# Decoder layer on eight cores: the next block's mixing and cross-attention moved within the FFN 2 loop, branch and memory output weights in fewer transfers

## The chip, the cores and the metric

The kernel runs on the 8 cores of one Trainium2 chip (trn2), the same program on each with its own part of the tokens. The metric is device time in microseconds of the slowest core; lower is better.

## What is computed

One decoder layer over a prompt (2 x 8192 tokens) and a sample group (128 x 8 tokens), model width 1024. Cut to what matters here:

```
h = h + 1/2 * SwiGLU_1(rms(h))                    FFN 1, width 2816
q_A, k_A, v_A, q_B, k_B, v_B, g_a, g_b = split(rms(h) @ W_in)
o_A = window attention; outs, lses = 3 dilated attentions
wts = softmax(stack(lses), axis=0)
o_b = sum(wts[..., None] * stack(outs), axis=0)   "mixing"
h = h + (sigmoid(g_a) * (o_a @ W_a) + sigmoid(g_b) * (o_b @ W_b)) @ w_out
h = h + cross_attn(h, mem_k, mem_v)               4 heads, 256 memory rows
h = h + 1/2 * SwiGLU_2(rms(h))                    FFN 2, width 2816
y = rms_final(h)
```

## The kernel before, in words

Each core owns 2176 tokens: 16 tiles of 128 prompt tokens and one tile of sample tokens. A planner (`Kernel.plan`) writes one list of steps in Python; each engine walks the same list and emits the instructions of the kinds that concern it, so the order of the list is the order of every engine's queue. PSUM's 8 banks are handed out by `Plan.take` in least-recently-used order, which fixes when a matmul has to wait for a bank to be emptied.

The last stage (`plan3`) works on four blocks, c0 to c3, of four tiles each (c3 has five, with the sample tile). FFN 2 of block c is a loop of 22 items (`plan_gu`, names `gu2`): an item is 16 matmuls of 128x512 into two banks (L1411), a tanh on ScalarE (L1624) and two VectorE operations (L1769, L1775). After it come six steps of the down projection (L1431). Into the 22 items of block c, `chain_at(nxt, f)` sets the chain of block c+1 for item number f; the numbers -4 to -1 are run before item 0:

- `ml`: SyncE loads the stored attention results of a tile, the three dilated outputs (L2863, `ob_d`) and the window output (L2864, `oa_d`).
- `mx`: the mixing of a tile on VectorE. Part 0 is a minimum and a difference (L2714, L2716), for which it waits for the tile's `ob_d` to land; ScalarE then takes an exponential (L2643). Part 1 is nine operations from L2719 to L2735.
- `ot`: TensorE transposes the mixed tile (L2627, 6 matmuls), ScalarE or VectorE copies it out (L2649, L2741).
- `br`: the branch projections, two steps of 6 matmuls at a time (L2562), each followed by three VectorE operations (L2760, L2762, L2770). The gates were computed earlier and lie in DRAM (`gl` loads them).
- `rows` with `out` and with `mo`: the output projections of the mixer and of the memory attention, two halves each (L2585; VectorE adds at L2779).
- `nq`, `mq`, `cross`: the norm, the query projection (L2599) and the attention over the memory rows, scores L1521, transposes L1547, values L1581, last transposes L2635. Block c3 has also four units with the cached memory of the samples (L2150, L2152, L2192, L2202).
- `plan_final`, `plan_ys` in items 0 and 1: the final norm of the block before (L1753 on VectorE) and its store to `y` by GpSimd's queue; the stored tile's slot is then free for `plan_load3`, which loads the tiles of the next block (`hs`, L2063).

Block c0's own chain runs before all this without an FFN loop, between gate projections of c2 and c3 (L2542).

Weights pass through a ring of three slots of 8 KB per partition. `Plan.job` numbers the transfers; number i uses slot i mod 3. SyncE issues transfer i+2 when its list reaches the step of transfer i (`sp_ahead`, L2051), and first waits until transfer i-1, which held that slot, has been used up. SyncE's queue is in order, so a wait in it holds every transfer behind it:

```
def sp_ahead(self, e, job):
    while self.sp_at < min(job.i + NW - job.lag, len(self.pl.jobs)):
        ...
            self.w_free(e, j)
```

A `gu2` transfer (1 MB) serves two items; a `br` transfer (384 KB) two steps `br`; a `mo` transfer (512 KB) one half. In an earlier stage GpSimd casts the late weights to bf16 scratch in DRAM, one transfer at a time in the order of the list `late` (`plan_pw`).

In this text a loop is named by the block whose FFN 2 it is: the loop of c0 carries the chain of c1, and so on; the loop of c3 carries none. Item f is the f-th of the 22, from 0.

Of the kernel before, what the change touches and what calls it, by code (L numbers as in the profile page):

```python
# [12 lines left out]
D = 1024  # L13
# [23 lines left out]
class Plan:  # L37
# [57 lines left out]
    def close_jobs(self):  # L95
        for j in self.jobs:
# [7 lines left out]
           "gate": (4, 4096), "br": (4, 1536), "out": (2, 4096), "mq": (1, 4096), "mk": (1, 4096), "mv": (1, 4096), "mo": (2, 2048)}  # L104


class Kernel:
# [979 lines left out]
    def plan_br(self, b, j):  # L1087
        s = self.step("br")
        s.b, s.j = b, j
        if j % 2 == 0:  # L1090
            b.brjob = self.pl.job("br", j // 2, 1536)
        s.job = b.brjob
        s.a, s.g = self.pl.take(), self.pl.take()
        s.tail = self.pl.take() if b.TB > 512 else None
        s.last = s.tail or s.g
        if j % 2:
            s.job.done = (self.full[s.last.i], s.last.k)
        s.mm = self.pl.nth("mm")
        b.br.append(s)

    def plan_rows(self, b, half, name, kc):

        s = self.step("rows")
        s.b, s.half, s.name, s.kc = b, half, name, kc
        s.job = self.pl.job(name, half, kc * 512)
        s.fills = [self.pl.take() for _ in b.tiles]
        s.job.done = (self.full[s.fills[-1].i], s.fills[-1].k)
        for t, f in zip(b.tiles, s.fills):
            t.down[half] = f
# [86 lines left out]
    def chain_at(self, b, f):  # L1196
# [3 lines left out]
        if f == 7 and not first:  # L1200
            self.plan_load3(b)
        if f == -4 and not first:
            self.plan_gl(b, (0, 1, 2))
        for x in range(nt):
            p = x if b.c == 3 else x + 1
            if f == -4:
                self.plan_ml(b, x)
                b.ml[x] = self.mls[-1]
            if f == p:
                self.plan_mx(b.ml[x], 0)  # L1210
            if f == p + 1:
                self.plan_mx(b.ml[x], 1)
            if f == p + 3:
                self.plan_ot(b.ml[x], b, x)
        for j in range(0, 8, 2):
            if f == 8 + j // 2:
                self.plan_br(b, j)
                self.plan_br(b, j + 1)
                if b.c == 3 and j == 0:
                    self.plan_gl(b, (3, 4))  # L1220
        if f == 12:
            if b.c == 3:
                for s in range(4):
                    self.plan_cl(s)
            self.plan_rows(b, 0, "out", 8)
        if f == 13:
            self.plan_rows(b, 1, "out", 8)
            b.rout = b.tiles[-1].down[1]
            if b.c == 3:
                for s in range(8):  # L1230
                    self.plan_cl(s, True)
        for x in range(nt):
            if f == 14 + x // 2:
                self.plan_nc(b.nq[x])
        for x in range(nt):
            if f == 13 + x // 2:
                self.plan_nq(b, x)
        for x in range(nt):
            if f == 13 + x // 2:
                self.plan_nb(b.nq[x])  # L1240
        if f == 16:
            for j in range(4):
                self.plan_mq(b, j)
        for x in range(12 if b.c == 3 else 8):
            if f == min(21, 17 + x // 2):
# [1304 lines left out]
    def pe_br(self, e, s):  # L2550
        b = s.b
        if s.j % 2 == 0:
# [4 lines left out]
        wv = self.wslot[s.job.slot][:, 0:1536].rearrange("p (k c) -> p k c", k=6)  # L2557
# [15 lines left out]
    def pe_rows(self, e, s):  # L2573
        self.wjob(e, s.job)
        act = self.m if s.name == "out" else self.omT
        if s.name == "out":
# [4 lines left out]
        wv = self.wslot[s.job.slot][:, 0:s.kc * 512].rearrange("p (k c) -> p k c", k=s.kc)  # L2581
# [391 lines left out]
def make_in_maps(inp):  # L2973
# [13 lines left out]
    for g in range(2):  # L2987
# [7 lines left out]
        "w_gate": _pairs(gate[:, 0:D], gate[:, D:2 * D], 256), "w_br": _tiles(np.concatenate([ba, bb], 0), 256),  # L2995
        "w_out": _tiles(f("w_out")[0], 512), "w_mq": _tiles(f("w_mem_q")[0], 512), "w_mk": _tiles(f("w_mem_k")[0], 512),
        "w_mv": _tiles(f("w_mem_v")[0], 512), "w_mo": _tiles(f("w_mem_o")[0], 512),
# [68 lines left out]
```

## Time and profile before

| | us |
|---|---|
| median of 3 runs | 2818.8 (2810.95 to 3072.93) |
| the profiled execution, its own time | 2803.0 |
| its span, slowest core (core 5) | 2801.4 |
| spans of the eight cores | 2777.5 to 2801.4 |
| TensorE busy in the span | 2347.1 (84%) |
| VectorE, ScalarE, GpSimd busy | 1209.4, 920.5, 391.6 |
| last stage, loops of c0, c1, c2 | 1987.7 to 2642.3 from the span's start |

The span runs from the first to the last instruction of the slowest core; 1.6 us of the execution's time lie outside it. Busy shares are averages over stages with different limits, so they say little of one loop; a loop is read from its own stretch.

### The profile page before, as it was taken

To read this page: it belongs to the slowest core of one execution; us is meant where nothing else is said; L and a number is where in the kernel's file an instruction comes from. 1 tells how busy PE (TensorE), PEld (TensorE's weight loads), DVE (VectorE), ACT (ScalarE), POOL (GpSimd) and SP (SyncE) were. 2 spreads that over 40 slices of the span, in tenths; PEclk is the share of its full clock that TensorE was granted. 3 is DMA by queue.
4 is the path that set the end of the run, shared out by engine and by line. 5 is a ranking of instruction groups with operands and counts; after the bars stand their busy time and mean duration, and the time that the engine had idled before them with its cause. 6 is when DMAs were issued, how large, how long until landed. Compare 5 with 4: busy or idle time off the path is not lost.

```text
span 2801.4 us, 45351 instructions; the slowest of 8 cores (2777.5 to 2801.4 us)
## 1 busy us (share of the span) xinstructions
PE 2347.1 (84%) x13976; PEld 1167.4 (42%) x13976; DVE 1209.4 (43%) x2452; ACT 920.5 (33%) x2194; POOL 391.6 (14%) x798
## 2 busy tenths in 40 slices
PE   4998955798698798898688998778888898797997
PEld 2554422344244344344344543334334344344453
DVE  3432422354255345455345433443553643654442
ACT  2110311343244245244234437944212122124221
POOL 1000201111111111111334421121000100000101
PEclk9999988899799899999899999889899999998999
DMA  7557789657655854844976856342633633643432
GB/s 187 127 140 183 226 150 185 191 164 151 171 181 146 178 196 137 202 152 133 175 190 137 174 175 221 133 156 98 213 132 114 224 128 121 236 155 117 156 125 103
DMA packets 104453, 454.11 MB, mean 162 GB/s; under 512 B 21280, under 2 KB 34208, under 8 KB 72192
## 3 DMA queue, kind: packets, MB, share of 16 engines
q1 hardware_dynamic: 69056, 323.36, 34.1%
q0 software_dynamic: 35168, 127.85, 24.2%
q8 instruction: 125, 2.05, 0.3%
q14 instruction: 104, 0.85, 0.1%
HBM read 468.73 MB, written 102.31 MB: 204 GB/s over the span
## 4 chain that ended last, share of the span: by engine, by line
PE 60%; DMA 16%; DVE 7%; issue 7%; ACT 7%; POOL 2%; DVEq 0%; ACTq 0%; POOLq 0%; SPq 0%
PE ps L1411 22%; PE ps L1431 16%; DMA arena<-wscr 4%; PE ps L1447 4%; PE ps L2585 3%; DMA ob_d<-arena 3%; DMA o_kv<-arena 2%; ACT arena L1711 2%; PE ps L2542 2%; DMA arena<-cdk 1%; PE ps L1418 1%; PE ps L1397 1%; DVE arena L1873 1%; DMA o_mem<-arena 1%; DVE arena L1753 1%
## 5 line engine op out<-in xcount | busy, mean ns | idle before, releaser
L1411 PE MATMUL ps<-arena 128*128 128x512 bf16 x4224 | 988.8, 392 | 87.6 <-DMA arena<-wscr 55.7
L1411 PEld LDWEIGHTS ps<-arena 128*128 128x128 bf16 x4224 | 416.2, 101 | 583.8 <-issue 154.4
L1431 PE MATMUL ps<-arena 128*128 128x512 bf16 x2200 | 487.1, 381 | 7.4 <-DMA arena<-w_d 5.6
L1769 DVE SCALAR_TENSOR_TENSOR arena<-arena,ps 128x512 f32<-128x512 f32 x264 | 181.4, 687 | 520.0 <-ACT arena L1624 519.9
L1624 ACT ACTIVATE arena<-ps 128x512 f32<-128x512 f32 x264 | 158.2, 600 | 523.2 <-PE ps L1411 515.8
L1431 PEld LDWEIGHTS ps<-arena 128*128 128x128 bf16 x2200 | 213.1, 98 | 260.8 <-issue 15.1
L1711 ACT ACTIVATE arena<-ps,arena 128x256 bf16<-128x256 f32 x384 | 176.7, 474 | 230.0 <-DVE arena L1873 229.8
L1753 DVE SCALAR_TENSOR_TENSOR arena<-arena 128x1024 bf16<-128x1024 f32 (+1 forms) x136 | 173.6, 1280 | 120.9 <-POOL arena L1958 93.8
L1611 ACT ACTIVATE arena<-arena 128x1024 bf16<-128x1024 f32 x136 | 143.2, 1054 | 242.3 <-DVE arena L1787 85.4
L1775 DVE TENSOR_TENSOR arena<-ps,arena 128x512 bf16<-128x512 f32 x264 | 182.2, 690 | 67.4 <-PE ps L1411 57.6
L1956 POOL TENSOR_SCALAR arena<-arena 128x1 f32<-128x1 f32 x136 | 31.1, 229 | 1272.4 <-ACT arena L1611 1268.9
L1447 PE MATMUL ps<-arena 128*128 128x512 bf16 (+1 forms) x680 | 173.9, 408 | 23.8 <-DMA arena<-wscr 12.3
L1873 DVE TENSOR_REDUCE arena<-ps 128x2 f32<-128x512 f32 x192 | 123.2, 685 | 111.4 <-PE ps L1533 71.7
L1787 DVE SCALAR_TENSOR_TENSOR arena<-ps,arena 128x512 f32<-128x512 f32 x100 | 67.6, 689 | 160.7 <-PE ps L1431 159.7
L1397 PE MATMUL ps<-arena 128*128 128x128 bf16 x952 | 73.9, 225 | 62.4 <-DVE arena L1753 62.4
L1617 ACT ACTIVATE arena<-ps 128x1024 bf16<-128x1024 bf16 x59 | 60.5, 1025 | 190.2 <-PE ps L1397 189.9
L1447 PEld LDWEIGHTS ps<-arena 128*128 128x128 bf16 x680 | 67.6, 104 | 100.9 <-issue 45.0
L2542 PE MATMUL ps<-arena 128*128 128x512 bf16 x384 | 95.5, 401 | 10.9 <-ACT arena L1711 8.1
L1397 PEld LDWEIGHTS ps<-arena 128*128 128x128 bf16 x952 | 63.0, 101 | 85.7 <-issue 67.3
L1958 POOL TENSOR_TENSOR arena<-arena 128x1 f32<-128x1 f32 x136 | 93.8, 690 | 20.8 <-POOL arena L1956 2.7
L2585 PE MATMUL ps<-arena 128*128 128x512 bf16 x408 | 93.2, 388 | 3.8 <-DMA arena<-wscrcmo 2.6
L1760 DVE COPY arena<-ps 128x1024 bf16<-128x1024 bf16 x60 | 41.1, 685 | 110.5 <-PE ps L1397 110.5
(218 smaller groups left out, 2309.9 us busy)
## 6 DMA issues: line engine op xcount, KB each, us to landing
arena<-wscr SPq DMA_DIRECT2D x109, 1024.0 KB, 6.7
arena<-wscrcgu SPq DMA_DIRECT2D x44, 1024.0 KB, 5.9
wscr<-arena SPq DMA_DIRECT2D x20, 1024.0 KB, 7.1
arena<-wscrcgate SPq DMA_DIRECT2D x16, 1024.0 KB, 7.4
arena<-wscrcd SPq DMA_DIRECT2D x16, 1024.0 KB, 5.0
arena<-hs SPq DMA_DIRECT2D x30, 512.0 KB, 7.1
arena<-w_gu POOLq DMA_DIRECT2D x11, 1024.0 KB, 9.0
wscrcgu<-w_gu POOLq DMA_DIRECT2D x11, 1024.0 KB, 11.3
```

Of the source, the lines that this page charges most:

```text
L1397: ins = e.transpose(out=self.psb(f)[:, k * 128:(k + 1) * 128], in_=u[:, k * 128:(k + 1) * 128], identity=self.identb)
L1411: ins = e.matmul(self.ps[f.i][:, 0:512], lhsT=wv[:, w, k, col], rhs=s.b.uTf[:, k, 0:512], start=(k == 0), stop=(k == 7))
L1431: ins = e.matmul(self.ps[f.i][:, :], lhsT=s.b.hT[:, s.f0 + k, x * 128:(x + 1) * 128], rhs=wv[:, k, :], start=(s.part == 0 and k == 0), sto ...
L1447: ins = e.matmul(self.ps[f.i][:, 0:nw], lhsT=self.uTm[:, k, n.col:n.col + 128], rhs=wv[:, k, :], start=(k == 0), stop=(k == 7))
L1624: e.activation(out=t[:, 0:512], in_=self.ps[s.g.i][:, :], func=AF.Tanh, scale=0.5).then_inc(self.free[s.g.i], 1)
L1711: ins = e.activation(out=P[:, h * 256:(h + 1) * 256], in_=self.ps[f.i][:, (h % 2) * 256:(h % 2) * 256 + 256], func=AF.Exp, bias=ost[:, k, ...
L1753: e.scalar_tensor_tensor(out=self.x[n.t.slot] if n.gain == GFINAL else self.u[n.i % 2], in0=self.x[n.t.slot], scalar=self.rs[:, n.i % 8:n. ...
L1769: e.scalar_tensor_tensor(out=t[:, 0:512], in0=t[:, 0:512], scalar=1.0, in1=self.ps[g.i][:, :], op0=ALU.add, op1=ALU.mult).then_inc(self.fr ...
L1775: e.tensor_tensor(out=s.b.hT[:, s.f, 0:512], in0=self.ps[u.i][:, :], in1=t[:, 0:512], op=ALU.mult).then_inc(self.free[u.i], 1)
L1873: e.tensor_reduce(out=out, in_=self.ps[f.i][:, :].rearrange("p (h k) -> p h k", h=2), axis=AX.X, op=ALU.max, negate=True).then_inc(self.s_ ...
L2542: ins = e.matmul(self.ps[f.i][:, :], lhsT=wv[:, s.w, k, col], rhs=b.uTp[:, k, 0:512], start=(k == 0), stop=(k == 7))
L2585: ins = e.matmul(self.ps[f.i][:, :], lhsT=act[:, k, x * 128:(x + 1) * 128], rhs=wv[:, k, :], start=(k == 0), stop=(k == s.kc - 1))
```

## The change

Three things are edited.

1. In the chain of c1, c2 and c3 the mixing comes earlier: part 0 of tile x stood at item x+1 and part 1 at x+2, and now they stand at x-1 and x (in c3, before: x and x+1). The transposes of c1 and c2 come one item sooner, at x+3; so do the branch steps (items 7 to 10, before 8 to 11), the mixer's output rows, the norm and the query projection. c3 keeps its places for these. The loads of the next block's tiles stand at item 5 instead of 7.
2. The cross-attention's steps begin at item 16 instead of 17. c1 and c2 spread eight steps over items 16 to 20 (before 17 to 20), c3 twelve steps over 16 to 21, two each (before the last four all at 21). c3's query projection stays at item 16.
3. The branch weights come in two transfers of 768 KB instead of four of 384 KB, and the memory output weights in one of 1 MB instead of two of 512 KB; this holds for all four blocks. The list `late` has 27 entries instead of 30.

```diff
-           "gate": (4, 4096), "br": (4, 1536), ... "mo": (2, 2048)}
+           "gate": (4, 4096), "br": (2, 3072), ... "mo": (1, 4096)}
@@ plan_br
-        if j % 2 == 0:
-            b.brjob = self.pl.job("br", j // 2, 1536)
+        if j % 4 == 0:
+            b.brjob = self.pl.job("br", j // 4, 3072)
-        if j % 2:
+        if j % 4 == 3:
             s.job.done = (self.full[s.last.i], s.last.k)
@@ plan_rows
-        s.job = self.pl.job(name, half, kc * 512)
+        if name == "out" or half == 0:
+            b.rjob = self.pl.job(name, half, 4096)
+        s.job = b.rjob
@@ chain_at
+        lead = 0 if first else 1
-        if f == 7 and not first:
+        if f == 5 and not first:
             self.plan_load3(b)
-            p = x if b.c == 3 else x + 1
+            p = x if b.c == 3 else x + 1 - lead
-            if f == p:
+            if f == p - lead:
                 self.plan_mx(b.ml[x], 0)
-            if f == p + 1:
+            if f == p + 1 - lead:
                 self.plan_mx(b.ml[x], 1)
             if f == p + 3:
                 self.plan_ot(b.ml[x], b, x)
-            if f == 8 + j // 2:
+            if f == 8 + j // 2 - (1 if lead and b.c < 3 else 0):
                 self.plan_br(b, j)
-        if f == 12:
+        after = f + (1 if lead and b.c < 3 else 0)
+        if after == 12:
...
-            if f == min(21, 17 + x // 2):
+            if f == (17 + x // 2 if first else 16 + x * 5 // (10 if b.c == 3 else 8)):
                 self.plan_cross(b, x)
@@ pe_br
-        wv = self.wslot[s.job.slot][:, 0:1536].rearrange("p (k c) -> p k c", k=6)
+        wv = self.wslot[s.job.slot][:, s.j // 2 % 2 * 1536:s.j // 2 % 2 * 1536 + 1536].rearrange("p (k c) -> p k c", k=6)
```

The new lines push the line numbers of the changed kernel up by 5 or 6 (L1769 is its L1774, L2714 its L2720).

VectorE at the start of the loop of c1, from the last copy of the down projection's norms: L1769 and L1775 are an item, L1753 x2 two final norms, L2714 and L2716 part 0 of a tile's mixing, L2719 to L2735 its part 1. Before:

```order
L1760 COPY arena<-ps 128x8x128
L1769 SCALAR_TENSOR_TENSOR arena<-arena,ps 128x512
L1775 TENSOR_TENSOR arena<-ps,arena 128x512
L1753 SCALAR_TENSOR_TENSOR arena<-arena 128x1024 x2
L1769 SCALAR_TENSOR_TENSOR arena<-arena,ps 128x512
L1775 TENSOR_TENSOR arena<-ps,arena 128x512
L1753 SCALAR_TENSOR_TENSOR arena<-arena 128x1024 x2
L2714 TENSOR_REDUCE arena<-arena 128x4
L2716 TENSOR_TENSOR arena<-arena 128x12
L1769 SCALAR_TENSOR_TENSOR arena<-arena,ps 128x512
```

The same place in the changed kernel, where L2720 and L2722 are part 0, L1774 and L1780 an item, and part 1 begins at L2725:

```order
L1765 COPY arena<-ps 128x8x128
L2720 TENSOR_REDUCE arena<-arena 128x4
L2722 TENSOR_TENSOR arena<-arena 128x12
L1774 SCALAR_TENSOR_TENSOR arena<-arena,ps 128x512
L1780 TENSOR_TENSOR arena<-ps,arena 128x512
L1758 SCALAR_TENSOR_TENSOR arena<-arena 128x1024 x2
L2725 TENSOR_TENSOR arena<-arena 128x12
L2727 TENSOR_REDUCE arena<-arena 128x4
L2729 RECIPROCAL arena<-arena 128x4
L2731 TENSOR_TENSOR arena<-arena 128x12
```

Part 0 of the first tile now stands ahead of item 0, and its part 1 behind item 0; before, they stood behind items 1 and 2.

TensorE in the same loop, from its start: an item is x16 (L1411), an `ot` x6 (L2627), two branch steps x12 (L2562). Before:

```order
L1411 MATMUL ps<-arena 128x512 x80
L2627 MATMUL ps<-arena 128x128 x6
L1411 MATMUL ps<-arena 128x512 x16
L2627 MATMUL ps<-arena 128x128 x6
L1411 MATMUL ps<-arena 128x512 x16
L2627 MATMUL ps<-arena 128x128 x6
L1411 MATMUL ps<-arena 128x512 x16
L2627 MATMUL ps<-arena 128x128 x6
L1411 MATMUL ps<-arena 128x512 x16
L2562 MATMUL ps<-arena 128x512 x12
```

In the changed kernel:

```order
L1416 MATMUL ps<-arena 128x512 x64
L2633 MATMUL ps<-arena 128x128 x6
L1416 MATMUL ps<-arena 128x512 x16
L2633 MATMUL ps<-arena 128x128 x6
L1416 MATMUL ps<-arena 128x512 x16
L2633 MATMUL ps<-arena 128x128 x6
L1416 MATMUL ps<-arena 128x512 x16
L2633 MATMUL ps<-arena 128x128 x6
L1416 MATMUL ps<-arena 128x512 x16
L2567 MATMUL ps<-arena 128x512 x12
```

Each transpose stands one item sooner, and so does the first pair of branch steps.

SyncE's queue in the loop of c1, from behind the `oa_d` loads to the first `out` weights. Before:

```order
L2051 DMA arena<-wscrcgu 128x4096 x3
L2051 DMA arena<-wscrcbr 128x1536
L2063 DMA arena<-hs 128x1024 x4
L2051 DMA arena<-wscrcbr 128x1536
L2051 DMA arena<-wscrcgu 128x4096
L2051 DMA arena<-wscrcbr 128x1536 x2
L2051 DMA arena<-wscrcgu 128x4096
L2051 DMA arena<-wscrcout 128x4096 x2
```

In the changed kernel:

```order
L2056 DMA arena<-wscrcgu 128x4096 x2
L2056 DMA arena<-wscrcbr 128x3072
L2068 DMA arena<-hs 128x1024 x4
L2056 DMA arena<-wscrcgu 128x4096
L2056 DMA arena<-wscrcbr 128x3072
L2056 DMA arena<-wscrcgu 128x4096
L2056 DMA arena<-wscrcout 128x4096
L2056 DMA arena<-wscrcgu 128x4096
```

One `gu2` transfer that stood ahead of the four `hs` loads now stands behind them, and no two branch transfers stand between `gu2` transfers.

## Rows read from the trace of the kernel before

**Rows 1.** Busy time by stretch, core 5: length, PE, PEld, DVE, ACT, POOL, PEclk, DMA share, GB/s

```profile
1987.70:2184.20 196.50, 175.77 (x889) 82.75 (x890) 96.26 (x168) 43.21 (x91) 7.83 (x16) 0.94 0.39 133
2184.20:2385.60 201.40, 175.25 (x888) 82.75 (x889) 101.24 (x172) 46.41 (x98) 14.82 (x28) 0.94 0.45 157
2385.60:2642.30 256.70, 215.34 (x1251) 107.66 (x1252) 133.69 (x253) 65.62 (x138) 15.82 (x32) 0.95 0.47 162
```

**Rows 2.** TensorE alone by stretch: length, busy, granted clock, DMA share, GB/s

```profile
2242.00:2248.30 6.30, 6.27 (x17) 0.57 0.19 68
```

**Rows 3.** Who waited for whom, 1987.7 to 2642.3: us in total, times, longest

```profile
PE ps L1411 <- DMA arena<-wscrcgu: 24.3, 8, 4.7
...
PE ps L2627 <- DVE arena L2735: 18.2, 10, 4.7
```

**Rows 4.** TensorE in order of time, loop of c1: start, us, ..., [idle before <-releaser]

```profile
2228.91 2.75 PE L2562 MATMUL ps<-arena 128*128 128x512 bf16 x12
2231.50 3.62 PE L1411 MATMUL ps<-arena 128*128 128x512 bf16 x16
2234.96 2.75 PE L2562 MATMUL ps<-arena 128*128 128x512 bf16 x12
2242.03 6.23 PE L1411 MATMUL ps<-arena 128*128 128x512 bf16 x16 [4.32 <-DMA arena<-wscrcgu]
...
2259.52 3.61 PE L1411 MATMUL ps<-arena 128*128 128x512 bf16 x16 [2.63 <-DMA arena<-wscrcgu]
```

**Rows 5.** SyncE's queue in order of time, loop of c1

```profile
2235.25 0.32 SPq L2051 DMA_DIRECT2D arena<-wscrcgu  x1
2235.71 2.44 SPq L2051 DMA_DIRECT2D arena<-wscrcbr  x2
```

**Rows 6.** TensorE, loops of c1 and c2: late gate-up weights and late mixing

```profile
2202.82 5.30 PE L1411 MATMUL ps<-arena 128*128 128x512 bf16 x16 [4.69 <-DMA arena<-wscrcgu]
...
2223.47 0.80 PE L2627 MATMUL ps<-arena 128*128 128x128 bf16 x6 [2.21 <-DVE arena L2735]
...
2404.27 0.74 PE L2627 MATMUL ps<-arena 128*128 128x128 bf16 x6 [4.68 <-DVE arena L2735]
```

**Rows 7.** TensorE, memory output rows of c0

```profile
1964.47 5.08 PE L2585 MATMUL ps<-arena 128*128 128x512 bf16 x16 [2.61 <-DMA arena<-wscrcmo]
```

**Rows 8.** VectorE in order of time, loop of c1

```profile
2186.84 0.69 DVE L1769 SCALAR_TENSOR_TENSOR arena<-arena,ps 128x512 f32<-128x512 f32 x1 [2.94 <-ACT arena L1624]
...
2192.20 0.68 DVE L1769 SCALAR_TENSOR_TENSOR arena<-arena,ps 128x512 f32<-128x512 f32 x1
...
2197.59 0.17 DVE L2714 TENSOR_REDUCE arena<-arena 128x4 f32<-128x12 f32 x1
...
2198.98 0.69 DVE L1769 SCALAR_TENSOR_TENSOR arena<-arena,ps 128x512 f32<-128x512 f32 x1 [0.94 <-ACT arena L1624]
...
2205.15 0.69 DVE L1769 SCALAR_TENSOR_TENSOR arena<-arena,ps 128x512 f32<-128x512 f32 x1 [0.94 <-ACT arena L1624]
```

**Rows 9.** The first dilated-output load of the loop of c1

```profile
L2863 SPq DMA_DIRECT2D arena<-ob_d x1: 428/428/428, 2179.4 to 2179.4; - x1
...
DMA to landing us min/median/max: 12.6/12.6/12.6
```

**Rows 10.** VectorE alone, loop of c2, item 8 and its branch pair: length, busy (instructions)

```profile
2432.80:2440.05 7.25, 6.33 (x13) 1.00 0.00 0
```

**Rows 11.** TensorE, cross-attention: c0, the loop of c0, the loop of c2

```profile
1934.40 0.65 PE L1521 MATMUL ps<-arena 128*128 128x256 bf16 x4 [1.16 <-ACT arena L2680]
...
2132.44 0.38 PE L2635 MATMUL ps<-arena 128*128 128x128 bf16 x4 [1.33 <-DVE arena L2799]
...
2583.54 1.89 PE L2192 MATMUL ps<-arena 128*128 128x512 bf16 x8 [1.42 <-ACT arena L1728]
```

**Rows 12.** DMA issues, 2160 to 2230: count, KB each, median us to landing

```profile
y<-arena POOLq DMA_DIRECT2D x4, 512.0 KB, 10.6
...
arena<-wscrcbr SPq DMA_DIRECT2D x2, 384.0 KB, 3.1
```

More of the change, by code:

```diff
@@ L103 @@
 WSHAPES = {"gu1": (11, 4096), "d1": (6, 4096), "gu2": (11, 4096), "d2": (6, 4096), "in": (4, 4096), "hkv": (1, 4096), "ha": (1, 2048),
-           "gate": (4, 4096), "br": (4, 1536), "out": (2, 4096), "mq": (1, 4096), "mk": (1, 4096), "mv": (1, 4096), "mo": (2, 2048)}
+           "gate": (4, 4096), "br": (2, 3072), "out": (2, 4096), "mq": (1, 4096), "mk": (1, 4096), "mv": (1, 4096), "mo": (1, 4096)}
 class Kernel:
@@ L1104, in plan_rows @@
         s.b, s.half, s.name, s.kc = b, half, name, kc
-        s.job = self.pl.job(name, half, kc * 512)
+        if name == "out" or half == 0:
+            b.rjob = self.pl.job(name, half, 4096)
+        s.job = b.rjob
         s.fills = [self.pl.take() for _ in b.tiles]
-        s.job.done = (self.full[s.fills[-1].i], s.fills[-1].k)
+        if name == "out" or half == 1:
+            s.job.done = (self.full[s.fills[-1].i], s.fills[-1].k)
         for t, f in zip(b.tiles, s.fills):
@@ L1225, in chain_at @@
             self.plan_rows(b, 0, "out", 8)
-        if f == 13:
+        if after == 13:
             self.plan_rows(b, 1, "out", 8)
@@ L1232, in chain_at @@
         for x in range(nt):
-            if f == 14 + x // 2:
+            if after == 14 + x // 2:
                 self.plan_nc(b.nq[x])
         for x in range(nt):
-            if f == 13 + x // 2:
+            if after == 13 + x // 2:
                 self.plan_nq(b, x)
         for x in range(nt):
-            if f == 13 + x // 2:
+            if after == 13 + x // 2:
                 self.plan_nb(b.nq[x])
-        if f == 16:
+        if after == 16:
             for j in range(4):
@@ L2551, in pe_br @@
         b = s.b
-        if s.j % 2 == 0:
+        if s.j % 4 == 0:
             self.wjob(e, s.job)
@@ L2575, in pe_rows @@
         act = self.m if s.name == "out" else self.omT
+        c0 = s.half * 2048 if s.name == "mo" else 0
         if s.name == "out":
@@ L2580, in pe_rows @@
                 e.wait_ge(self.free[u.mt.i], u.mt.fr)
-        wv = self.wslot[s.job.slot][:, 0:s.kc * 512].rearrange("p (k c) -> p k c", k=s.kc)
+        wv = self.wslot[s.job.slot][:, c0:c0 + s.kc * 512].rearrange("p (k c) -> p k c", k=s.kc)
         for x, f in enumerate(s.fills):
```

4 lines of the change are left out of this document (2 added, 2 removed).

## The prediction

> **What bounds the kernel now.** I read the page first for the span, 2801.4 us on core 5 (the table of times). Then the busy time by stretch, one stretch for each FFN 2 loop that carries a chain [rows 1]: TensorE is busy 175.8 of 196.5 us in the loop of c0, 175.3 of 201.4 in that of c1 and 215.3 of 256.7 in that of c2. It is the bound in all three, and 20.7, 26.1 and 41.4 us without it are all that a better order could give there. Some busy time is slow too: right behind a wait the granted clock of one item is 0.57 of full speed, so most of it ran at the lower of the two levels (1.2 of 2.4 GHz) [rows 2]. Then the waits between engines [rows 3]: TensorE waits 24.3 us in 8 pieces for gate-up weights, and 18.2 us in 10 pieces, ahead of the transposes, for the mixing on VectorE. These two the change aims at. Last the engines in order of time, to see what each wait hangs on.
>
> **Weights.** In the loop of c1 [rows 4] two branch steps take 2.59 us from start to start and an item 3.46 us, and then the item that begins a new weight pair idles 4.32 us. Its transfer was issued at 2235.25, with two branch transfers right behind it [rows 5], when the item that used up its slot had ended; only two branch steps, 2.6 us, lay between release and need, against 2242.03 - 2235.25 = 6.8 us that it took. The next pair is the same with 2.63 us. Two such waits stand in each of the three loops. Of the eight pieces of [rows 3] two are of another kind, 4.69 us behind the bulk loads at the start of c1's loop [rows 6] and one of 0.3 (24.3 less the rest), so six pieces hold 24.3 - 4.7 - 0.3 = 19.3 us. Two of the six items behind them also ran slow: 6.23 us for 3.62 [rows 4] is 2.6, and the loop of c0 has one like it; together some 5.5 us. Sum 24.8.
>
> After the change the branch weights take two places in the ring. In c1 and c2 the transfer for items 10 and 11 waits only for the first branch transfer, used up after item 8; between lie item 9 and two branch steps, 3.46 + 2.59 = 6.05 us. The two prices in the trace are 6.8 (with two branch transfers beside it) and, for the second of the pair, with a 1 MB transfer behind it, 2.59 + 2.63 and the steps into and out of the wait, some 5.4 [rows 4]. I take 0.3 us of wait in each loop (between 0 and 0.8). The transfer for items 12 and 13 gets over 10 us of cover. c3 keeps item 8 ahead of its first branch step and gets more. **Gain 24.8 - 0.6 = 24.2 us** (bounds: 19.3, if the slow items stay, and 25).
>
> **Memory output.** In c0's own chain the second half idles 2.61 us for its transfer and then takes 5.08 where 16 such matmuls take 3.62 [rows 7, 4]: 4.1 us. One transfer, prefetched behind the query's, removes both. The gate transfer behind it has the two halves (7 us) as cover. In the same chain the wait for the third branch transfer passes to the gate transfer behind it, which comes no sooner: 0. **Gain 4.1** (bounds 0 and 4.1).
>
> **Mixing: earlier is not free.** Here the order on VectorE decides. In the loop of c1 item 0 is multiplied at 2186.84 and the minimum of tile 0 stands at 2197.59, behind two items and four final norms [rows 8], with no wait. The data it reads were issued at 2179.4 and took 12.6 us to land, that is until 2192.0 [rows 9]. In the changed order that minimum stands ahead of item 0, and so does ScalarE's exponential, which waits for it. VectorE and ScalarE are in order, so item 0 waits for the landing and for the exponential and tanh behind it (0.9 us, as in the 0.94 of [rows 8]): 2193.5 instead of 2186.8. From there I add up steps: item with two norms 2192.20 - 2186.84 = 5.4; item with a tile's mixing 2205.15 - 2198.98 = 6.2, of which the item is 1.4; so item, norms and mixing some 10.1. Item 1 starts at 2203.6, item 2 at 2213.7, item 3 at 2219.9. Before: 2192.2, 2199.0, 2205.2. Banks pass this on: an item takes two of the eight and a transpose one, so item 5 on TensorE needs item 2's to be emptied, 2214.4, where it had started right behind item 4, at 2202.8 + 5.3 = 2208 [rows 6]. Followed to the end of item 8 and the first pair of branch steps, TensorE is there at 2236.3, against 2231.5 before [rows 4]. The waits ahead of the transposes, the last of them 2.21 us [rows 6], go, but a longer one for banks takes their place: **loss 4.8**. The bounds are a gain of 5 (data 6 us sooner, only the old waits gone) and a loss of 12 (each of items 4 to 7 at VectorE's full pace).
>
> The loop of c2, same steps: landing 3 us later than VectorE wants it, 4.7 us idle ahead of its first transpose now [rows 6], which stays in most part as a bank wait. I get 2.8 us later at the first branch pair: **loss 2.8**, and 1.2 more since with the weights on time VectorE, which takes 7.25 us for an item and a branch pair of 640 columns [rows 10], is slower there than TensorE (3.46 + 2.59 x 5/4 = 6.7). The loop of c0 has no final norms, and its data land before item 0; the same sum gives item 8 and the branch pair 2.6 us sooner: **gain 2.6** (bounds 0 and 5.6). Net of the mixing: **loss 6.2**.
>
> **Cross-attention.** The four-unit chains of c1 and c2 keep most of their waits, as the steps that wait for each other still share an item. The last one, 1.33 us for the last transpose [rows 11], gets item 20 in front: 2 x 1.3. In c3 the split of the last four steps puts item 21 ahead of the values that now idle 1.42 us, but the scores now follow the query projection at once; c0, which has that order, pays 1.16 for it [rows 11]. **Gain 2.9.** The earlier casts (three fewer entries, same bytes) I cost at nothing, as GpSimd's queue carries them beside matmuls; should they collide with a load, 0 to 2 us.
>
> **Sum:** 24.2 + 4.1 - 6.2 + 2.9 = 25.0 us, from a profiled execution of 2803.0 (span 2801.4 and 1.6 around it) to 2778. The median of the runs shown is 2818.8, their lowest 2810.95; the middle of these two and the profiled one is 2811, and 2811 - 25 = 2786 is the forecast.
>
> **Rivals.**
>
> *Only part comes back (2803).* VectorE becomes the pace from item 0 to the last branch pair. For it: an item on VectorE also waits 0.94 for ScalarE and some 0.4 for TensorE, which I let vanish in the four branch items. If they stay, 4 x 1.35 x 3 loops = 16 us of the 25 go; 2811 - 9 is 2802 to 2803. Against it: in the loop of c2 these waits are as good as absent in the 7.25 us [rows 10] once VectorE is the later engine, and with four fifths of the columns that is 5.8 for the pair and item of c0 and c1, nearly even with 6.05.
>
> *SyncE is held by the tile loads (slower, 2813).* They moved from item 5 to ahead of the transfer for items 8 and 9. Each waits for the store of the block before to `y`, and that store took 10.6 us to land [rows 12]. With the final norms late (the fourth ends near 2208), the last store lands at 2219 or, if it takes the 15 us that a bulk start can cost, 2223; then 2 MB of tiles and the weights behind them would land at 2235, and TensorE wants them between 2226 and 2233. At the worst 9.6 + 2.6 slow = 12 us in the loop of c1, and 14 in that of c2 with its fifth tile: 26 or 27, against 25 gained. It decides from a landing of item 8's weights at some 2237. Against it: the loads have 7 us of slack as I count. The loop of c0 has no such store.
>
> *Fewer transfers pay by themselves (2767).* A branch load of 384 KB takes 3.1 us to land [rows 12] and the 1 MB one 5.4, which puts a fixed 1.7 us on each. The change saves three transfers in each of four blocks, 12 x 1.7 = 20 us on top, if the queue is what TensorE waits for. Against it: the branch transfers are issued long before use, and the late ones are late by their issue. The Trainium skill, page "DMA: Bandwidth & Descriptors", section "Anatomy of one DMA", puts about 2.0 us on each DMA plus its bytes at 436 GB/s; by it the 12 would save some 24 us, an estimate that no row bears out as time on TensorE.
>
> *The change does nothing that lasts (2811).* The waits for weights only move to the next transfer of the ring, as in c0.
>
> **How the numbers follow.** Forecast 0.58, part comes back 0.24, tile loads hold SyncE 0.08, transfers pay 0.06, nothing 0.04. The forecast's own range is 2776 to 2797, from the bounds of its terms (gain 15 to 35). For 8 in 10 I reach to the partial rival and the transfers' on the other side and add the 8 us by which runs of one kernel differ here: 2765 to 2813. All cases lie within 2% (56 us), about what a measurement of this kernel can tell from no change: faster by more than that 0.02, within 0.96, slower 0.02.
>
> **What would show it.** Right: in the loops of c0, c1 and c2 no wait of TensorE for gate-up weights behind the branch steps over 1 us, the c0 wait for memory output weights gone. VectorE idle ahead of the minimum of tile 0 in the loops of c1 and c2 by 3 to 6 us, and TensorE's item 5 there later than before, counted from the loop's start. Wrong: if that minimum does not wait, or the weights for items 8 and 9 come late, or the item 10 wait stays near 4 us.

## The result, and the profile after

The changed kernel took 2788.2 us (median of 5, 2782.7 to 2885.0) against 2824.7 of the kernel before in the same comparison: ratio 0.9889 with a 95% interval of [0.9853, 0.9924]. In two of the five executions of before and one of the five of the changed kernel the cores of a die ran at a lower granted clock; the ratio compares the others, 2786.7 against 2818.1 us on average. That is 1.1% faster, clear of the noise but under the 2% from which it would be called faster. The forecast was 2786.0, as 25.0 us less than 2811; the ratio says 31 us less (21 to 41) than 2818.

The slowest core of the profiled execution is now core 1. Core 5, whose rows were shown of the kernel before, spans 2779.3 us (before 2801.4), so the two can be laid side by side. Its three loops, with the columns of [rows 1]:

```profile
1995.60:2178.00 182.40, 171.33 (x888) 81.83 (x888) 95.72 (x167) 43.20 (x91) 7.83 (x16) 0.96 0.42 147
2178.00:2373.00 195.00, 171.46 (x888) 82.06 (x888) 101.09 (x172) 46.07 (x98) 14.82 (x28) 0.95 0.48 163
2373.00:2620.20 247.20, 213.07 (x1251) 107.03 (x1252) 133.44 (x253) 65.62 (x138) 15.81 (x32) 0.95 0.48 167
```

The loops are 14.1, 6.4 and 9.5 us shorter, 30.0 in all. TensorE does the same work in 10.5 us less (555.9 busy against 566.4), as less of it ran behind a wait at the lower clock (PEclk 0.96, 0.95 and 0.95 against 0.94, 0.94 and 0.95); the other 19.5 us were idle. In the loop of c0 idle time fell from 20.7 to 11.1 us, in that of c1 only from 26.1 to 23.5: something took the place of the waits that went.

Who waited for whom in the three loops, as [rows 3]:

```profile
PE ps L2633 <- DVE arena L2741: 18.3, 4, 6.5
DVE arena L2720 <- DMA arena<-ob_d: 18.1, 2, 10.5
...
PE ps L1586 <- DVE arena L1895: 10.5, 3, 4.2
...
PE ps L2633 <- DVE arena L1774: 5.5, 6, 2.2
...
PE ps L1416 <- DVE arena L1774: 2.6, 2, 1.3
```

No line of TensorE waiting for `wscrcgu` is left in this view; it was 24.3 us in 8 pieces. Mixing still costs TensorE 18.3 us, now in 4 long pieces instead of 10 short ones, and two kinds of wait for item operations (L1774, 8.1 us) have been added. The cause is in the second line: in two loops VectorE itself waits for the dilated outputs, 18.1 us.

TensorE in order of time at the start of the loop of c1, where [rows 4] and [rows 6] were read before:

```profile
2178.03 13.97 PE L1416 MATMUL ps<-arena 128*128 128x512 bf16 x64 [1.20 <-DVE arena L1765]
2198.54 0.80 PE L2633 MATMUL ps<-arena 128*128 128x128 bf16 x6 [6.54 <-DVE arena L2741]
2199.14 4.99 PE L1416 MATMUL ps<-arena 128*128 128x512 bf16 x16
2208.94 0.80 PE L2633 MATMUL ps<-arena 128*128 128x128 bf16 x6 [4.81 <-DVE arena L2741]
2211.02 5.84 PE L1416 MATMUL ps<-arena 128*128 128x512 bf16 x16 [1.29 <-DVE arena L1774]
...
2232.78 2.75 PE L2567 MATMUL ps<-arena 128*128 128x512 bf16 x12
2235.37 3.62 PE L1416 MATMUL ps<-arena 128*128 128x512 bf16 x16
2238.83 2.75 PE L2567 MATMUL ps<-arena 128*128 128x512 bf16 x12
2241.42 3.62 PE L1416 MATMUL ps<-arena 128*128 128x512 bf16 x16
2244.87 2.75 PE L2567 MATMUL ps<-arena 128*128 128x512 bf16 x12
```

These rows are core 5's, and its wait was the longest of the eight cores (5.2 to 10.5 us in this loop). The second half of this piece is the gain: items and branch steps follow each other at 3.46 and 2.59 us with no bracket. The first half is the price: 6.54 and 4.81 us idle ahead of the first two transposes, and items of 4.99 and 5.84 us behind them. Item 8 and the first pair of branch steps are done at 2232.78, that is 54.8 us after the loop's start; before it was 2231.50 - 2184.20 = 47.3.

VectorE in the same time, to compare with [rows 8]:

```profile
2177.10 0.68 DVE L1765 COPY arena<-ps 128x1024 bf16<-128x1024 bf16 x1
2188.28 0.17 DVE L2720 TENSOR_REDUCE arena<-arena 128x4 f32<-128x12 f32 x1 [10.49 <-DMA arena<-ob_d]
2188.55 0.18 DVE L2722 TENSOR_TENSOR arena<-arena 128x12 f32<-128x12 f32 x1
2189.67 0.69 DVE L1774 SCALAR_TENSOR_TENSOR arena<-arena,ps 128x512 f32<-128x512 f32 x1 [0.94 <-ACT arena L1629]
...
2199.80 0.69 DVE L1774 SCALAR_TENSOR_TENSOR arena<-arena,ps 128x512 f32<-128x512 f32 x1 [0.94 <-ACT arena L1629]
...
2210.19 0.69 DVE L1774 SCALAR_TENSOR_TENSOR arena<-arena,ps 128x512 f32<-128x512 f32 x1 [0.94 <-ACT arena L1629]
...
2216.63 0.69 DVE L1774 SCALAR_TENSOR_TENSOR arena<-arena,ps 128x512 f32<-128x512 f32 x1 [1.22 <-ACT arena L1629]
```

A minimum of 0.17 us stands idle for 10.49 us, and item 0, whose matmuls ended some 3.5 us into the loop, waits behind it: 2189.67 - 2178.03 = 11.6 us after the loop's start, against 2186.84 - 2184.20 = 2.6 before. From there items follow at 10.1, 10.4 and 6.4 us, where 10.1, 10.1 and 6.2 had been added up.

SyncE's queue, the place of [rows 5] and of the tile loads:

```profile
2192.13 0.32 SPq L2056 DMA_DIRECT2D arena<-wscrcbr  x1
2192.60 18.27 SPq L2068 DMA_DIRECT2D arena<-hs  x4
2216.99 0.32 SPq L2056 DMA_DIRECT2D arena<-wscrcgu  x1
...
2235.66 0.32 SPq L2056 DMA_DIRECT2D arena<-wscrcgu  x1
```

The tile loads do hold the queue, for 18.3 us, until 2210.9. The weights for items 8 and 9 are issued at 2216.99, land 5.5 us later and are wanted at 2229.33. Those for items 10 and 11 go out at 2235.66, land 4.9 us later and are used at 2241.42 without a wait, so only 0.9 us was to spare.

c0's own chain, core 5, where [rows 7] stood further on:

```profile
1889.42 2.75 PE L2567 MATMUL ps<-arena 128*128 128x512 bf16 x12
1896.29 3.57 PE L2547 MATMUL ps<-arena 128*128 128x512 bf16 x8 [4.12 <-DMA arena<-wscrcgate]
1899.66 3.68 PE L2567 MATMUL ps<-arena 128*128 128x512 bf16 x12
...
1970.38 7.07 PE L2591 MATMUL ps<-arena 128*128 128x512 bf16 x32
1977.29 3.62 PE L2547 MATMUL ps<-arena 128*128 128x512 bf16 x16
```

The memory output (L2591 at 1970.38) runs as 32 matmuls in one piece. But the gate matmuls behind the branch steps now wait 4.12 us for their weights and take 3.57 us for 8 matmuls that take 1.89 elsewhere; the branch pair behind them takes 3.68 for 2.75. The granted clock from 1896.3 to 1903.2 is 0.62 of full speed.

### The profile page after: what moved, and what is told of

Its sections match the earlier page's. It is cut to its first block, busy times and chain, and to the rows that moved or that the text cites. A ratio compares the mean times of both kernels' runs of the same rounds, so it can differ in the third digit from the quotient of the medians.

```text
span 2786.7 us, 45301 instructions; the slowest of 8 cores (2763.8 to 2786.7 us)
## 1 busy us (share of the span) xinstructions
PE 2339.2 (84%) x13976; PEld 1165.6 (42%) x13976; DVE 1209.6 (43%) x2452; ACT 919.5 (33%) x2194; POOL 390.0 (14%) x795
## 3 DMA queue, kind: packets, MB, share of 16 engines
q0 software_dynamic: 35120, 127.85, 24.3%
## 4 chain that ended last, share of the span: by engine, by line
PE 60%; DMA 17%; ACT 7%; issue 7%; DVE 7%; POOL 2%; DVEq 0%; SPq 0%; ACTq 0%; POOLq 0%
PE ps L1416 22%; PE ps L1436 15%; DMA arena<-wscr 5%; PE ps L1452 4%; DMA ob_d<-arena 4%; PE ps L2591 3%; DMA o_kv<-arena 2%; PE ps L2547 2%; ACT arena L1716 2%; DMA o_mem<-arena 2%; PE ps L2567 2%; PE ps L1423 1%; PE ps L1402 1%; DVE arena L1758 1%; DVE arena L1878 1%
## 5 line engine op out<-in xcount | busy, mean ns | idle before, releaser
L1774 DVE SCALAR_TENSOR_TENSOR arena<-arena,ps 128x512 f32<-128x512 f32 x264 | 181.3, 687 | 479.7 <-ACT arena L1629 479.7
L1780 DVE TENSOR_TENSOR arena<-ps,arena 128x512 bf16<-128x512 f32 x264 | 182.3, 691 | 63.8 <-PE ps L1416 53.4
L1452 PE MATMUL ps<-arena 128*128 128x512 bf16 (+1 forms) x680 | 168.0, 398 | 13.4 <-DMA arena<-w_in 11.3
L2591 PE MATMUL ps<-arena 128*128 128x512 bf16 x408 | 89.8, 379 | 1.2 <-ACT arena L2706 0.9
```

What stands on the lines that cost most here:

```text
L1452: ins = e.matmul(self.ps[f.i][:, 0:nw], lhsT=self.uTm[:, k, n.col:n.col + 128], rhs=wv[:, k, :], start=(k == 0), stop=(k == 7))
L1774: e.scalar_tensor_tensor(out=t[:, 0:512], in0=t[:, 0:512], scalar=1.0, in1=self.ps[g.i][:, :], op0=ALU.add, op1=ALU.mult).then_inc(self.fr ...
L1780: e.tensor_tensor(out=s.b.hT[:, s.f, 0:512], in0=self.ps[u.i][:, :], in1=t[:, 0:512], op=ALU.mult).then_inc(self.free[u.i], 1)
L2591: ins = e.matmul(self.ps[f.i][:, :], lhsT=act[:, k, x * 128:(x + 1) * 128], rhs=wv[:, k, :], start=(k == 0), stop=(k == s.kc - 1))
```

## The experiments

One execution of one core is not enough for terms of 2 to 5 us. So each run is also read as the length of each loop, from TensorE's first item to that of the next loop: the median over the eight cores of the profiled execution. In the loops these medians differ by up to 1.5 us between two executions of the same kernel, in the chain by 3.3; e_casts, which changes nothing in the last stage, lies 2.7 from after_again in the loop of c1. So a difference under 3 us in one loop is not shown by this table alone. "Chain" is c0's own chain, from its first transpose to the loop of c0.

```
                   ratio to before           chain  loop c0  loop c1  loop c2
before             -                         129.4   195.1    197.6    255.1
before_again       0.9998 [0.9964, 1.0032]   130.7   195.4    198.3    256.6
after              0.9889 [0.9853, 0.9924]   130.0   182.3    192.9    248.3
after_again        0.9880 [0.9845, 0.9916]   126.7   182.7    191.7    248.4
e_casts            0.9880 [0.9842, 0.9919]   128.2   182.4    194.4    248.2
e_chain_only       0.9947 [0.9921, 0.9973]   130.9   184.9    196.5    253.2
e_transfers_only   0.9896 [0.9877, 0.9915]   126.5   187.8    190.7    249.6
e_cross            0.9887 [0.9860, 0.9913]   126.0   186.6    188.2    247.5
e_mix              0.9866 [0.9832, 0.9899]   127.0   182.7    191.3    246.5
e_hs               0.9878 [0.9857, 0.9898]   126.9   182.8    191.4    248.0
e_best             0.9857 [0.9819, 0.9894]   128.7   182.6    187.9    244.8
```

**The two kernels again** (before_again, after_again), unchanged.

> A control: the kernel before against itself, with a profile on this chip. In the pair of profiles at hand the changed kernel reached the first transpose of c0's chain 4 to 17 us later, core by core, than the kernel before (median 12), and then won it back in the last stage. Theory A (the cast transfers, now ordered two or three places sooner, load the early blocks): this profile reaches that transpose near 1842 to 1857 us on its cores, as before. Theory B (the early part differs by chance from execution to execution): it comes anywhere between 1842 and 1870. Ratio 1.00.

> The changed kernel again, on the same chip as the next ones. Theory A: the first transpose of c0 at 1852 to 1870 us again, block 2 and 3 of the first stage some 10 us longer each than in the kernel before and block 6 some 17 shorter. Theory B: those differences change size or sign. Loops of c0, c1, c2 at 182, 191 to 195, 248 to 252 us either way. Ratio 0.989.

The kernel before gave itself, 0.9998. The changed one gave 0.988. In its repeat VectorE waited less at the start of the loop of c1 (core 5, VectorE in order of time):

```profile
2159.18 0.17 DVE L2720 TENSOR_REDUCE arena<-arena 128x4 f32<-128x12 f32 x1 [6.90 <-DMA arena<-ob_d]
```

6.90 against 10.49 us: when the data land differs from one execution to the next. The first branch pair with item 8 ended 51.2 us after the loop's start there and 54.8 in the first execution. So the loss at this place is 3.9 and 7.4 us in the two, with the predicted 4.8 between them. The part before the last stage also moves: TensorE's first transpose of c0's chain starts at 1857.6 and 1846.5 us in the two executions of the changed kernel and at 1851.2 and 1855.5 in those of the kernel before. Four to eleven us of a total say nothing of the change.

**The casts in their old slots** (e_casts). The list has empty places, so that each late weight is cast at the step where it was before:

```diff
-self.late = [(n, g) for n in ("gate", "br", "out", "mq", "mo", "gu2", "d2") for g in range(WSHAPES[n][0])]
+L = lambda n: [(n, g) for g in range(WSHAPES[n][0])]
+self.late = L("gate") + [("br", 0), None, ("br", 1), None] + L("out") + L("mq") + [None] + L("mo") + L("gu2") + L("d2")
```

> The changed kernel with empty places in the list of casts, so that each weight is cast in the slot where it was before (within one). Theory A: the first transpose of c0 comes 8 to 12 us sooner than in the changed kernel of the same call, blocks 2, 3 and 6 last as before the change, the last stage is unchanged, and the ratio is 0.985 to 0.986. Theory B: no difference beyond 0.2% from the changed kernel, ratio 0.989.

The ratio is that of the changed kernel. The casts do change the early stage, block by block. Over the eight cores its blocks 2, 3 and 6 take 259.5, 218.1 and 225.2 us here, and 264.5, 231.4 and 207.4 in after_again; but the five blocks from 2 to 6 take 1126.8 and 1125.5 in all. The earlier casts lengthen two blocks and give it back in a third. Executions differ more than that: the same sum is 1137.9 in the first one of the changed kernel, and 1129.2 and 1135.5 in the two of before. No part of the total is seen to come from the casts; one of a few us can't be ruled out. The theory that they cost 8 to 12 us is not borne out: c0's first transpose comes 2.3 us sooner than in after_again, and the ratio is the same.

**Only the new places, old transfers** (e_chain_only), and **only the new transfers, old places** (e_transfers_only):

```diff
-           "gate": (4, 4096), "br": (2, 3072), ... "mo": (1, 4096)}
+           "gate": (4, 4096), "br": (4, 1536), ... "mo": (2, 2048)}
@@ the other kernel: all of chain_at as before
-        lead = 0 if first else 1
-        if f == 5 and not first:
+        if f == 7 and not first:
...
-            p = x if b.c == 3 else x + 1 - lead
+            p = x if b.c == 3 else x + 1
```

The first kernel also has `plan_br`, `plan_rows`, `pe_br` and `pe_rows` as before; the second has the cross-attention and the tile loads too at their old items.

> The new places of the chain with the old transfers (four for the branch weights, two for memory output). By the prediction's sums the weights for items 10 and 11 still come late: their slot is freed by a branch transfer only one branch pair and an item, or less, ahead, so of the 24 us for weights some 5 to 15 stay away; memory output in c0 keeps its 4 us. Theory W (merged transfers carry the gain): ratio 0.993 to 0.998. Rival C (the chain's places carry it): ratio 0.988 to 0.991, waits behind the branch steps under 1 us without merging.

> The merged transfers with the chain where it was. By the prediction's own sums the weights for items 10 and 12 then have an item and more of cover (the ring is as in c3), so the whole 24 us of weights and 4 of memory output come, and the 6 us that the mixing costs do not: ratio 0.989 to 0.991, loops of c0, c1, c2 at about 187, 188, 250 us, no wait for gate-up weights behind the branch steps. Rival (the transfers need the new places too, as the new places needed the transfers): ratio 0.994 or above, waits of 2 to 4 us left in each loop.

The transfers alone give 0.9896, nearly all of the ratio, and in the three loops four fifths of the gain: 7.5, 7.3 and 6.3 us (against the mean of the two executions of before). The places alone give 0.9947, and most of their gain is in the loop of c0: 10.4, 1.5 and 2.7 us. The two do not add: summed over the three loops they are 21.0 and 14.5 us, which would make 35.4, and together they give 25.9. The overlap of 9.5 us is seen in the waits of e_chain_only (core 5, the three loops):

```profile
PE ps L1413 <- DMA arena<-wscrcgu: 11.1, 4, 3.3
```

The places alone shorten the weight waits from 24.3 to 11.1 us, and the larger transfers would have taken away that part too. With the transfers alone the mixing waits stay as they were (e_transfers_only, TensorE, loop of c1):

```profile
2164.06 3.61 PE L1414 MATMUL ps<-arena 128*128 128x512 bf16 x16 [0.77 <-DMA arena<-wscrcgu]
...
2175.57 0.80 PE L2631 MATMUL ps<-arena 128*128 128x128 bf16 x6 [2.56 <-DVE arena L2739]
...
2188.62 0.75 PE L2631 MATMUL ps<-arena 128*128 128x128 bf16 x6 [2.20 <-DVE arena L2739]
```

**The transfers and the wider cross-attention** (e_cross), with mixing, transposes, branches and tile loads in their old places:

```diff
-            if f == min(21, 17 + x // 2):
+            if f == (17 + x // 2 if first else 16 + x * 5 // (10 if b.c == 3 else 8)):
                 self.plan_cross(b, x)
```

> As before, and the cross-attention from item 16 on and wider; the mixing, branch steps and output rows stay where they were. Against the transfers alone the prediction's sum gives 0 to 3 us; the changed kernel's trace suggests more in the loop of c2, where the part behind the output rows was 7 us shorter: 4 to 8 us there, 0 to 2 in the loops of c0 and c1. If the cross part of c2 is the new places' doing, the loop of c2 takes 243 to 246 us; if it is the late weights' (slow clock), it takes 250 as with the transfers alone.

1.2, 2.5 and 2.1 us less than e_transfers_only in the three loops, 5.8 together. The loop of c2 takes 247.5, between the 243 to 246 and the 250 expected. What then separates it from the changed kernel is the earlier mixing with its chain (the places of c3's output rows, norm and query projection are the same in both) and the tile loads: 4.1 us gained in the loop of c0, 4.1 lost in that of c1 and 0.9 lost in that of c2. On core 5 the loop of c1 began with one long wait of the kind of [rows 6]:

```profile
2180.14 5.35 PE L1414 MATMUL ps<-arena 128*128 128x512 bf16 x16 [6.20 <-DMA arena<-wscrcgu]
```

It took 188.2 us all the same, the median of the cores. Of the four mixing waits of e_transfers_only (1.38, 2.56, 1.55 and 2.20 us) only the last was left behind it: such a wait takes the place of others. In the kernel before too, core 5 with its 4.69 us is only 1.6 us behind the median core when the first nine items and the first branch pair are done (47.3 for 45.7).

**Mixing one item later in c2 and c3 only** (e_mix), so that no minimum stands ahead of item 0 in the loops of c1 and c2:

```diff
-            if f == p - lead:
+            if f == p - (b.c == 1):
                 self.plan_mx(b.ml[x], 0)
-            if f == p + 1 - lead:
+            if f == p + 1 - (b.c == 1):
                 self.plan_mx(b.ml[x], 1)
```

> The changed kernel with the mixing of c2 and c3 one item later each (part 0 of tile x at item x, part 1 at x+1); the mixing of c1, the branch steps and all else stay. Theory (the first minimum is blocked by its data's landing, and item 0 behind it): VectorE no longer idles 8 to 10 us ahead of that minimum, the loop of c1 falls from 191 to 195 us to 187 to 190 and that of c2 by 2 to 5 us; ratio 0.985. Rival (VectorE's sum of work sets the pace whatever the order): both loops stay within 1 us, ratio 0.988.

VectorE in the loop of c1 of e_mix (core 5):

```profile
2153.17 0.69 DVE L1774 SCALAR_TENSOR_TENSOR arena<-arena,ps 128x512 f32<-128x512 f32 x1 [2.94 <-ACT arena L1629]
...
2158.53 0.17 DVE L2720 TENSOR_REDUCE arena<-arena 128x4 f32<-128x12 f32 x1
```

The wait for the data is gone (on three of the other cores 0.6 to 2.6 us are left): item 0 comes 2.7 us after the loop's start (2150.49) and not 8.0 (after_again, 2160.57 - 2152.53). But TensorE, in the same loop, has only exchanged its waits:

```profile
2169.07 0.80 PE L2633 MATMUL ps<-arena 128*128 128x128 bf16 x6 [4.61 <-DVE arena L2741]
2169.67 5.93 PE L1416 MATMUL ps<-arena 128*128 128x512 bf16 x16
...
2181.91 0.50 PE L2633 MATMUL ps<-arena 128*128 128x128 bf16 x6 [2.52 <-DVE arena L2741]
...
2188.06 0.80 PE L2633 MATMUL ps<-arena 128*128 128x128 bf16 x6 [2.20 <-DVE arena L2741]
2188.66 4.98 PE L1416 MATMUL ps<-arena 128*128 128x512 bf16 x16
```

The transposes of c2 still stand one item sooner, while their mixing is later again; that was left so, and the waits ahead of them stay. Over the cores the first nine items and the first branch pair are done 2.4 us sooner than in after_again (49.0 for 51.4), and the rest of the loop gives back 1.5; on core 5 an item behind the norms' transposes takes 4.75 us there for 3.62. What is left is 0.4 us in the loop of c1 and 1.9 in that of c2, both within the noise, where 187 to 190 us and 2 to 5 less had been expected. The theory is half borne out: the idle minimum is the mixing's, but to remove it alone is not seen to shorten c1's loop.

**The tile loads at item 7 again** (e_hs):

```diff
-        if f == 5 and not first:
+        if f == 7 and not first:
             self.plan_load3(b)
```

> The changed kernel with the tile loads back at item 7. Theory (SyncE is held 18 us by the stores, but item 8's weights still come in time): no change, ratio 0.988 within 0.2%. Rival (the hold costs): 2 to 5 us less in the loops of c1 and c2.

0.9878, and the loops are those of after_again within 0.4 us. SyncE, which was held for 18.27 us, is held for 2.08:

```profile
2194.22 0.32 SPq L2056 DMA_DIRECT2D arena<-wscrcgu  x1
2194.69 2.08 SPq L2068 DMA_DIRECT2D arena<-hs  x4
```

TensorE was not waiting for anything behind that hold. The rival of the tile loads falls.

**The earlier places for c1 only** (e_best): the sums from e_cross say that they pay in the loop of c0 and cost in the other two.

```diff
-        lead = 0 if first else 1
+        lead = 1 if b.c == 1 else 0
```

> Each loop with the chain that was the shortest in it so far: the new places of mixing, transposes, branch steps and output rows only for c1 (loop of c0), the old ones for c2 and c3, the wider cross-attention and the merged transfers for all. Theory (the loops are independent, the new places pay only where the data have landed ahead of item 0): loops of 182 to 183, 188 to 189 and 246 to 248 us, the sum 5 us below the changed kernel's, ratio 0.985 to 0.987. Rival (a loop's gain is given back in the next): sum of the three loops as in the changed kernel, 622 to 624, ratio 0.988.

182.6, 187.9 and 244.8 us: the loop of c0 is the changed kernel's, that of c1 e_cross's, and that of c2 the shortest of all. In the loops of c1 and c2 only the tile loads differ from e_cross, and those cost nothing in e_hs; in both runs each core has the loop of c2 at 242.7 to 245.0 or at 247.5 to 248.2 us, so the 2.7 between the medians are not shown to be a gain. Together 615.3 against 622.8 in after_again. The ratio of the whole, 0.9857 [0.9819, 0.9894], is the lowest here, though its interval overlaps that of the changed kernel. So some 5 of the 7.5 us are the edit's, most of them in the loop of c1, where e_cross shows them too; that the whole is shorter than the changed kernel is not shown.

## Why the prediction came out, point by point

The terms of the sum act in different parts of a loop, so the loops are also divided, again as medians over the eight cores. In the loops of c0 and c1, *a* runs until the first nine items and the first branch pair are done, *b* from there to the end. In the loop of c2, *a* runs to the first output rows, *b* to the query projection, *c* to the end.

```
                   c0: a    b     c1: a    b     c2: a    b     c
before              42.5  151.6    45.7  151.8    81.4  39.2  135.5
before_again        42.3  152.8    45.7  152.0    82.0  37.9  134.8
after               40.0  142.5    51.2  140.9    78.2  39.2  131.9
after_again         40.1  142.5    51.4  140.9    77.7  37.7  131.6
e_transfers_only    43.4  144.5    45.7  144.3    74.9  39.2  135.4
e_cross             43.4  143.2    45.8  142.6    76.3  39.2  132.0
e_mix               40.0  142.6    49.0  142.4    76.4  38.5  132.0
```

**Weights, 24.2: held.** Two steps of a branch transfer and an item cover the next weights where two steps alone did not, and 0.0 us of wait is left where 0.3 in each loop had been taken. The cover was 5.8 us, 6.05 had been added up, and the transfer landed after 4.9, sooner than the 5.4 to 6.8 assumed. The waits gone are the 24.3 us of [rows 3], which also hold the 4.7 us at the start of c1's loop that no step claimed. That piece comes and goes (0.77 in e_transfers_only, 6.20 in e_cross). Behind the first branch pairs, where the term acts, the transfers alone bring 7.7, 7.6 and (*a* of c2) 6.8 us, 22.1 together, so the term was too large by 2. Items still run slow there, behind the mixing waits (core 5 has 4.75 and 5.08 us for 3.62 in the loop of c1). Not foreseen was that the new places alone would remove 13 of the 24.3 us.

**Memory output, 4.1: somewhat too large.** The wait and the slow half are gone as said. The wait for the third branch transfer passed to the gate transfer, as said, and at the same price. In the kernel before (core 5, TensorE):

```profile
1883.65 2.75 PE L2562 MATMUL ps<-arena 128*128 128x512 bf16 x12 [3.41 <-DMA arena<-wscrcbr]
1887.11 1.89 PE L2542 MATMUL ps<-arena 128*128 128x512 bf16 x8 [0.71 <-DMA arena<-wscrcgate]
```

3.41 + 0.71 is the 4.12 of the changed kernel. But in one piece it has slow matmuls behind it, 3.57 us for 1.89 and 3.68 for 2.75, and those 2.6 us were not in the sum. Over the cores the chain takes 129.4, 130.7 and 130.9 us in the three runs with the old transfers and 126.0 to 130.0, on average 127.5, in the eight with the new ones: 2.8 us.

**Mixing, 6.2 lost: held.** In *a* of the loop of c0 2.4 us gained, 2.6 forecast. In *a* of the loop of c1 5.6 lost, 4.8 forecast (core 5 alone shows 3.9 and 7.4 in the two executions). In the loop of c2 the first branch step starts at 51.1 and 50.8 us instead of 48.0 and 48.1, 2.9 lost, 2.8 forecast; at the output rows 3.0 are lost against e_transfers_only, 4.0 forecast with the slower VectorE. Net 6.2. The chain of causes is the one forecast: the minimum waits in both loops on every core, item 0 behind it, and TensorE starts item 5 of c1's loop 33.0 us after the loop's start (29.4 in the repeat) where it was 24.1. One size was wrong, the wait of the minimum: 3 to 6 us in the signs, 5.2 to 10.5 measured in the loop of c1 and 5.0 to 9.2 in that of c2. The prediction's own landing at 2192.0 already made it 8.1, as VectorE is free at 2183.9:

```profile
2183.22 0.68 DVE L1760 COPY arena<-ps 128x1024 bf16<-128x1024 bf16 x1
```

**What no step had counted.** In the loops of c0 and c1 the output rows, the norm and the query projection also move one item, and *b* is 0.7 and 1.7 us shorter than in e_cross (in e_casts the second is only 0.6). There the scores follow the query projection at once and wait 1.16 us for ScalarE (core 5, loop of c1); in the changed kernel an item stands between them. No run tests this move by itself. In the loop of c2 these steps keep their places. Its *b* is 39.2 or 37.7 us in the same kernel. On core 5, e_cross:

```profile
2436.59 8.80 PE L2589 MATMUL ps<-arena 128*128 128x512 bf16 x40
...
2456.62 5.30 PE L1414 MATMUL ps<-arena 128*128 128x512 bf16 x16
...
2463.74 8.85 PE L2603 MATMUL ps<-arena 128*128 128x512 bf16 x64 [1.37 <-ACT arena L1620]
```

and the changed kernel:

```profile
2464.64 8.80 PE L2591 MATMUL ps<-arena 128*128 128x512 bf16 x40
...
2484.68 3.62 PE L1416 MATMUL ps<-arena 128*128 128x512 bf16 x16
...
2490.11 8.85 PE L2605 MATMUL ps<-arena 128*128 128x512 bf16 x64 [1.37 <-ACT arena L1622]
```

The stretch is 27.2 us there and 25.5 here with the same steps and the same waits; the 1.7 are one item, which ran at a granted clock of 0.67 there and at full speed here.

**Cross-attention, 2.9: too small by half, in one loop.** From e_transfers_only to e_cross *b* of c0 and c1 falls by 1.3 and 1.7 us, where 1.3 each had been counted; these chains do keep most of their waits (on core 5, in the loop of c0, 6.2 us idle of 7.0 behind the query projection). *c* of the loop of c2 falls by 3.4, where 0.3 had been left, and this is the faulty step. On core 5 the 1.42 us ahead of the values are gone and 0.81 and 0.84 new ones stand ahead of the scores, much as forecast. But the first wait for the values, of 4.23 us, is down to 2.69, and TensorE is also busy 2.1 us less for the same matmuls.

**Casts, 0.** The sum held within what can be seen, and the reason did not. They are not carried beside matmuls unseen; they cost 5 and 13 us in two blocks and bring 18 in another.

**The sum, and some luck.** In the loops 20.9 us were forecast (24.2 - 6.2 + 2.9) and 25.9 came; by the parts of the loops it is 22.1 - 6.2 + 6.4 and 2.4 that no step had counted, 24.7. With the chain 25.0 were forecast and 28.7 came. The total landed 2 us from the forecast because two errors cancelled: the gain was 4 to 6 us larger than forecast, and the start was put at 2811 where the kernel before gave 2818 on average.

**The rivals.** *Only part comes back* does not hold: branch steps and items run at 2.59 and 3.46 without gaps. *SyncE is held by the tile loads*: the hold is real, 18.3 us, but ends at 2210.9, and the next weights go out only at 2216.99, when item 5 has freed their slot. They land at 2222.5, not at the 2237 of the rival, 6.8 us ahead of need, and e_hs removes the hold for nothing. *Fewer transfers pay by themselves*: the loops gain what the waits were, not 20 us on top. The Trainium skill, page "DMA: Bandwidth & Descriptors", section "Anatomy of one DMA", puts a fixed 2.0 us on each DMA that GpSimd issues (these are SyncE's), by which twelve fewer would be worth an estimated 24. e_transfers_only shows no such time beyond the waits that went and the slow matmuls behind them. *Nothing lasts* is ruled out by the interval, which also excludes the 8 or 9 us of the first rival and the 45 of the third.

## What to carry to other kernels

A transfer that is late by its issue is mended by what stands between the release of its slot and its use: making the transfers around it larger, so that a slot is released one item sooner, took away the 19 us of waits behind the branch steps, without a byte less being moved. Moving a step sooner on an in-order engine is a bet that its data are there; ask for every step that is moved to the front of a loop when its load was issued, and when it landed, and try the move loop by loop, since the same edit gained 4 us in one loop and lost 4 in the next. A wait at the start of a loop is not worth its length: one of 6.20 us stood in the place of three others. Read the gain from stretches of the trace over all cores when it is near 1%, as the total of one execution carries 4 to 11 us from elsewhere.

## What the runs showed that was not expected

Loads of the same bytes landed at different times after the same work: the first minimum of the loop of c1 waited 10.49 us in one execution and 6.90 in another of the same kernel, as the first load landed after 14.3 and 10.8 us, and from 5.2 to 10.5 us on the eight cores of one execution. A stage can take the same total with its blocks redistributed: the earlier casts moved up to 18 us from one block of it to others and left the sum at 1125.5 against 1126.8 us, with 12 us between two executions of one kernel. And a wait that is removed need not shorten the loop: in e_mix VectorE's 6.9 us are gone, TensorE is 2.4 us ahead after nine items, and 0.4 are left at the end of the loop.
